# Projection and prompt attention with the jobs in another order: both strided groups behind the sample rows, neighbouring blocks 4 to 15 last

### What is the reference?

```python
qa, ka, va, qb, kb, vb, ga, gb = split(x @ w_in)
qa, ka, qb, kb = rope(qa), rope(ka), rope(qb), rope(kb)
# A: 8 query heads, 2 kv heads, window 128, a learned sink per head
s = band_scores(qa, ka, 128); p = sink_softmax(s, sink); oa = p @ va
# B: 3 groups of 4 heads: (window, dilation) = (128, 1), (512, 4), (2048, 16)
for g, (win, dil) in enumerate(B_DIL):
    qg, kg, vg = stride_split(q, dil), stride_split(k, dil), stride_split(v, dil)
    s = band_scores(qg, kg, win // dil)          # blocks of 128 rows: own and previous block
    p, lse = softmax_lse(s); outs.append(p @ vg)
```

### Which lines change?

The order of the jobs and the slots of the x tiles change; no job, unit or operation is added or dropped.

```diff
     job("SN", 0)
     job("SD4", 0)
     job("SD16", 0)
-    for b in range(4, 8):
-        job("N", b)
     for r_ in range(16):
         job("D16", r_)
-    for s in range(8):
+    for s in range(16):
         job("D4", s)
-    for t in (2, 3):
-        for b in range(4 * t, 4 * t + 4):
-            job("N", b)
-        for s in range(4 * t, 4 * t + 4):
-            job("D4", s)
+    for b in range(4, NB):
+        job("N", b)
...
-    x_at = {0: [1, 2, 3], 1: [4], 2: [5], 3: [6], 4: [7, 8], 5: [9, 10], 6: [11, 12], 7: [13], 8: [14], 9: [15], 10: [16]}
+    x_at = {0: [1, 2, 3], 1: [4, 5], 2: [6, 7], 3: [8, 9], 4: [10, 11], 5: [12, 13], 6: [14, 15, 16]}
```

### Where does the old version spend its time?

One profiled execution on the slowest core, in us unless ns is written; L12 is line 12 of the kernel. 1 busy time (PEld: TensorE's weight loads), 2 busy tenths in 40 slices (PEclk: granted clock), 3 DMA queues, 4 the chain that ended last, 5 costly groups with the idle time before them and its releaser, 6 DMA issues. The chain is left out here.

```text
span 1431.7 us, 26343 instructions; the slowest of 8 cores (1415.4 to 1431.7 us)
## 1 busy us (share of the span) xinstructions
PE 1153.5 (81%) x7999; PEld 600.8 (42%) x7999; DVE 731.1 (51%) x1494; ACT 623.6 (44%) x1302; POOL 429.9 (30%) x618
## 2 busy tenths in 40 slices
PE   1599878997972665217999997299999999999996
PEld 0255555655552332113444443144444444444443
DVE  0276755776762676001344443146666666627565
ACT  0165654545562223001377778445555555511111
POOL 2244353332425123311266565512222221000000
PEclk8799999999996687558999998589999999999998
DMA  9732049100015699979022221347474534033331
GB/s 127 106 57 52 23 91 166 60 25 16 26 46 112 92 185 145 144 98 206 13 89 74 74 89 53 60 47 88 61 89 61 60 31 45 5 109 119 118 118 59
DMA packets 143353, 115.98 MB, mean 81 GB/s; under 512 B 62534, under 2 KB 127474, under 8 KB 143154
## 3 DMA queue, kind: packets, MB, share of 16 engines
q0 software_dynamic: 107120, 64.64, 33.5%
q1 hardware_dynamic: 36098, 49.67, 11.5%
HBM read 139.98 MB, written 30.27 MB: 119 GB/s over the span
## 5 line engine op out<-in xcount | busy, mean ns | idle before, releaser
L1681 PE MATMUL psum<-arena 128*128 128x512 bf16 (+1 forms) x1760 | 317.3, 344 | 0.7 <-DMA arena<-wup 0.7
L1681 PEld LDWEIGHTS psum<-arena 128*128 128x128 bf16 x1760 | 148.8, 98 | 169.2 <-issue 4.7
L624 PE MATMUL psum<-arena 128*128 128x512 bf16 (+3 forms) x952 | 200.5, 361 | 12.6 <-DMA arena<-wN 6.5
L1698 PE MATMUL psum<-arena 128*128 128x512 bf16 (+1 forms) x748 | 163.5, 381 | 4.3 <-DVE arena L1778 3.3
L792 ACT ACTIVATE arena<-psum,arena 128x256 bf16<-128x256 f32 (+1 forms) x320 | 115.9, 445 | 105.6 <-DVE arena L709 52.5
L580 POOL TENSOR_TENSOR arena<-arena 128x512 bf16<-128x512 f32 (+3 forms) x85 | 93.6, 1105 | 165.6 <-DVE arena L733 111.4
L1404 PE MATMUL psum<-arena 128*128 128x512 bf16 (+1 forms) x640 | 126.0, 352 | 15.1 <-PEq L925 7.6
L624 PEld LDWEIGHTS psum<-arena 128*128 128x128 bf16 (+1 forms) x952 | 102.4, 117 | 82.4 <-issue 23.1
L1790 DVE SCALAR_TENSOR_TENSOR arena<-arena 128x512 f32<-128x512 f32 x88 | 66.1, 752 | 133.0 <-ACT arena L1753 125.3
L1497 DVE TENSOR_TENSOR arena<-psum,arena 128x512 f32<-128x512 f32 (+1 forms) x80 | 44.6, 594 | 134.1 <-PE psum L1412 72.0
L1698 PEld LDWEIGHTS psum<-arena 128*128 128x128 bf16 (+1 forms) x748 | 73.8, 99 | 93.0 <-issue 7.0
(11 more groups left out here) (202 smaller groups left out, 1617.8 us busy)
## 6 DMA issues: line engine op xcount, KB each, us to landing
arena<-cb POOLq DMA_DIRECT2D x64, 256.0 KB, 18.5
arena<-wup POOLq DMA_DIRECT2D x44, 256.0 KB, 5.1
arena<-xp SPq DMA_DIRECT2D x16, 512.0 KB, 3.6
h_scr<-arena POOLq DMA_DIRECT2D x16, 512.0 KB, 2.9
arena<-h_scr SPq DMA_DIRECT2D x16, 512.0 KB, 4.0
y_p<-arena SPq DMA_DIRECT2D x16, 512.0 KB, 2.9
o_scr<-arena SPq DMA_DIRECT2D x48, 132.0 KB, 1.8
arena<-o_scr SPq DMA_DIRECT2D x16, 396.0 KB, 10.0
```

The source lines that it names most:

```text
L624: ins = pe.matmul(w_bank(key, nn, 0, 0, n), jb["x"](kc), jb["W"][:, kc, c0:c0 + nn], start=(kc == 0), stop=(kc == 7))
L1681: ins = pe.matmul(bank(2 * (c % 4) + part, TT_), wu[j % 3][:, kc, part * 128:(part + 1) * 128], hTv[:, kc, t0:t0 + TT_], start=(kc == 0), ...
L1698: ins = pe.matmul(bank(b0 + hf, 512, 0, 0, n), gT[:, j, s0:s0 + n], Wd[:, j, hf * 512:(hf + 1) * 512], start=(j == 0), stop=(j == NJ - 1))
```

### How fast was the old version?

| | before |
|---|---|
| median of 3 runs | 1429.19 us (1429.08 to 1433.57) |
| profiled execution, its own time | 1433.53 us |
| its span on the slowest core | 1431.7 us |
| TensorE busy (share of the span) | 1153.5 us (81%) |
| VectorE, ScalarE, GpSimd busy | 731.1, 623.6, 429.9 us |

### Faster or slower?

New time over old: 0.9896, so faster.

| | before | after |
|---|---|---|
| median (4 runs each, side by side) | 1430.41 us (1429.08 to 1433.57) | 1415.72 us (1413.48 to 1419.03) |
| ratio after to before | | 0.9896, 95% interval 0.9869 to 0.9923 |
| profiled execution, its own time | 1433.53 us | 1415.41 us |
| its span on the slowest core | 1431.7 us | 1413.7 us |
| length of the stage `front`, mean of 8 cores | 445.2 us | 429.7 us |

The length of `front` runs from the start of the core's span to TensorE's last instruction of that stage. Read in the same way, the stages behind (attention of the sample rows, merge, FFN) took 186.6, 275.1 and 517.7 us before and 183.2, 274.8 and 516.9 us after: 15.5 of the 20.0 us between these two traces lie in `front`.

A forecast was written before the change was run, and what follows sets the result against it. It took TensorE, idle waiting for ScalarE's exponentials, to set the changed stage's pace; 22 us removed less 18 added gave a gain of about 4 us: 1426 us, 8 times in 10 between 1416 and 1437.

The forecast's parts named there:

- The main cause: In the changing stage, nearly all TensorE idle time waits for ScalarE's exponentials, where slots have too few projection columns.
- the term for removed idle time: Three times, three strided jobs carrying neighbouring blocks' units: 7.3 and 7.9 us idle, third taken alike; about 22 us go.
- the granted clock: A lower granted clock in the long end of slots without a piece may take 2 us.
- the thin end: Nine slots without a piece at the stage's end, where the old end had three; a lower clock there may take 2 us.
- The terms that were added: Losses in the stage: plus 7 us at the bare end, 5 us in neighbouring jobs, 4 us for x tiles.
- The units of N13 to N15 behind the last piece: Last three neighbouring blocks' units in nine bare slots: idle about 11 us, against about 4 at the old end; plus 7.
- Neighbouring jobs with neighbouring units: Nine jobs instead of three pair these; a slot loses about 0.3 us, so 18 more slots add 5 us.
- The x tiles asked for sooner: Tiles must be there three jobs sooner, through two buffers, each load issued behind GpSimd's rope work; 4 us put on that.
- The stages behind: The stages after the changed one start when it ends and keep their length.

### Why was the prediction wrong?

The prediction was 1426 us, a gain of 4 us; the kernel took 1415.72 us, a gain of 14.7 us, just outside the range.

**The main cause was named rightly.** The prediction said that TensorE idles where a slot has too few projection columns to fill its wait for exponentials, and that the change removes such slots. In the kernel before, nine strided jobs carry the three attention units of a neighbouring block, in 27 slots. There the transposes of one unit, their copy, the next unit's shift (the scaled largest score, which the exponentials subtract) and its exponentials wait for each other in a ring, 3.45 us in a slot without a piece, and the strided job's few columns don't fill it: the nine jobs took 101.3 us, 22.0 of them with TensorE idle, 16.5 of these waiting for exponentials. The change removes that pairing. The gain follows the count of such jobs: with nine left, only in another place (the dilation-16 jobs moved ahead of blocks 4 to 7, and the x tiles asked for sooner), the kernel took 1428.58 us, no gain (ratio 1.0015); with three left (only the later blocks reordered), 1419.54 us, ratio 0.9954; with none left, 0.9896 for the whole change. With the shift moved ahead of the copy in just those 27 units, and the order left as before, the nine jobs took 91.0 us, the waits for exponentials in them 4.3 us, the stage 428.7 instead of 445.2 us, and the kernel 1413.03 us in one execution (1405.0 us a core on the mean, against 1416.9 before); that shows the ring at work, though 14.9 us of idle time stayed in these jobs.

**First step that failed: the term for removed idle time.** The prediction put 22 us on the nine jobs, and they held 22.0. But the sum stopped there. The idle time in strided jobs with strided units, which it put at nothing, fell from 15.4 to 8.6 us though six more of them ran: 6.8 us more. Of these, 3.4 us lie in the strided job right behind each of the three groups, which still does the last transposes and values of the group (the three took 6.6, 6.2 and 6.2 us before, with 1.2, 1.1 and 1.1 idle, and 4.1, 4.4 and 4.4 us after, with none); 0.7 us in two other jobs; and 2.6 us in the stretch in which GpSimd issues the loads of the sample caches (11.1 us idle before, 8.5 after), whose cause was not isolated.

**Second step that failed: the granted clock, put on the wrong side.** The prediction charged 2 us for a lower clock in the thin end. Instead the same work kept TensorE busy 3.0 us less, 5 us from what was put. On the six cores with a complete record the time at the lower of the two levels (1.2 instead of 2.4 GHz) between 60 us and the end of the stage fell from 29.2 to 25.8 us, and TensorE's busy time within it from 25.5 to 20.8 us. Eight multiplications of 128x512 at the lower level, then at the higher, in the trace of before:

```profile
58.53 3.50 PE L624 MATMUL psum<-arena 128*128 128x512 bf16 x8
...
64.31 1.89 PE L624 MATMUL psum<-arena 128*128 128x512 bf16 x8
```

So about half of those 4.7 us, some 2.4 us, went by the clock (an estimate); core by core the time at the lower level scatters, from 25.1 to 40.9 us before and from 16.9 to 40.6 after. What TensorE did before the clock fell: on the slowest core, with the units of blocks 5 to 7 on the first three dilation-16 jobs, it left gaps of up to 1.4 us in most slots, and the 20 us from 180 us on, where this group ends, were granted 0.83; it fell there on four of the eight cores, and at the second and third group on all eight. With three extra multiplications in such gaps the same stretch was granted 1.00, the clock fell at none of the three groups, and the kernel took 1416.87 us (ratio 0.9934), although TensorE had more to do. The Trainium skill, TensorE: Matmul & The Clock Gate, section "HAM oscillation — how this bites in real kernels", tells of a clock that falls again in each wait for a DMA between short bursts of multiplications; the trace agrees that it falls where TensorE waits, 0.83 behind the gaps and 1.00 with them filled, but here many gaps of at most 1.4 us stood ahead of the fall, where the section's case has one long wait each time. The thin end did meet the lower level, for 4.4 to 18.0 us core by core (8.8 on the mean of eight). The mistake was to see the lower clock only where slots were to become thin, not where they were thin already.

**The terms that were added held.** The units of N13 to N15 behind the last piece: end idle 14.8 instead of 6.6 us, 8.2 where 7 were put. Neighbouring jobs with neighbouring units: 7.8 us idle in nine jobs instead of 1.6 in three, 6.2 where 5 were put. The x tiles asked for sooner: 2.6 us of idle time more (1.4 in the jobs up to the sample rows, 1.2 in the three behind), where 4 were put; TensorE's waits for x went from 40.4 to 42.4 us.

**The sum as measured in the stage:** 22.0 and 6.8 removed, 8.2, 6.2 and 2.6 added, 3.0 from busy time: 14.8 us, where the prediction had 22 removed, 16 added and 2 for the clock: 4 us. The stages behind kept their length but for 3.4 us in the attention of the sample rows (186.6 to 183.2 us), which took 182.1 to 182.6 us in three other kernels, one of them with the order of before, so that it is not put down to the change.

**What stays open.** With only the later blocks reordered the kernel gained 6.6 us, less than the 9.9 us by which the stage shrank in its trace, and the kernel before itself took 1430.41 us beside the change and 1426.88 us beside the experiments; so a whole-kernel time of one part of the change is known to a few us only. The jobs up to the sample rows took 117.5 us in the one trace of before and 115.7 to 116.2 us in the three traces of other kernels that leave them as they were, so that 1 to 2 us of each stage difference against before are not the edit's. Nor was the clock's part of each group measured by itself: the ring opened and the gaps filled both changed the clock along with the waits.

### What carries over to other kernels?

When two kinds of work are laid side by side in slots, look at what each slot has to hide: a unit whose steps wait for each other in a ring needs a partner with enough work in every slot, and three short pairings with too small a partner can cost more than one bare end. The Trainium skill, Perfetto Trace Analysis, section "Optimization Strategy", says that interleaving stretches with different limits may help; here the interleaving of before lost, 101.3 us for nine such jobs with 22.0 idle. Count the cost of a thin group to the end of the first full job behind it, and count the clock where the gaps are now, not only where the change will put them. And before reordering, ask whether the ring can be opened: one instruction moved ahead of another in 27 units took about as much off this stage (16.5 us) as the whole reordering (15.5 us).

### What did the runs show of the hardware that wasn't expected?

Gaps of up to 1.4 us each, in 20 us of which TensorE was busy for 15.4, were followed by a lower granted clock, 0.83 in the next 20 us of the slowest core; it fell in that place on four of the eight cores, and at the two later groups of such gaps on all eight. Multiplications whose result nobody uses, put into those gaps, halved the time at the lower clock in this stage (29.4 to 14.4 us) and made the kernel faster (ratio 0.9934), though a part of that gain lies in another stage and has no known cause.
